# A normalization factor sent to all partitions through memory instead of through TensorE

### Which function is being tuned?

```python
def rms_norm(x, g):
    xf = x.astype(jnp.float32)
    y = xf * lax.rsqrt(jnp.mean(xf * xf, axis=-1, keepdims=True) + RMS_EPS)
    return (y * g.astype(jnp.float32)).astype(x.dtype)

h = rms_norm(x, g_pre)                      # x: (1, 2048, 1024) float32
z = jnp.einsum('bsd,dp->bsp', h, w_in) + b_in
qa, ka, va, ga, qf, kf, vf, gf, fz, ma, mb = split_columns(z)
ya = swa_sink_attention(qa, ka, va, sinks, rel_bias) * silu(ga)
yb = forgetting_attention(qf, kf, vf, log_sigmoid(fz)) * silu(gf)
merged = sigmoid(ma) * (ya @ w_br_a) + sigmoid(mb) * (yb @ w_br_b)
out = x + rms_norm(merged @ w_out, g_post)
```

### What was edited?

From the fifth piece on (`FIRST` is 4), the reciprocals are stored to a row in device memory, and loaded back as a row broadcast to 128 partitions into the tile that held the diagonal. Both transfers are issued by GpSimd. The steps `ss` (the matmul of ones) and the diagonal are gone for these pieces, and `norm` moves one job later. In memory the factors of a two-tile piece lie interleaved, so VectorE reads them with a stride of two.

```diff
         def stages(p):
-            return [("sq", p), ("root", p), ("ss", p), None, ("hilo", p)]
+            if p < FIRST:
+                return [("sq", p), ("root", p), ("ss", p), None, ("hilo", p)]
+            return [("sq", p), ("root", p), ("row", p), ("norm", p), ("hilo", p)]
...
-            elif stage and stage[0] != "ss":
+            elif stage and stage[0] not in ("ss", "norm"):
                 add(stage)
             add(("evac", j))
+            if stage and stage[0] == "norm":
+                add(stage)
...
+    r_dram = nc.dram_tensor("factor_rows", [len(PIECES), PW], F32, kind="Internal").ap()
...
+                elif st[0] == "root" and st[1] >= FIRST:            
+                    p = st[1]
+                    n = tiles_before(p)
+                    pool.wait_ge(inverted, p - FIRST + 1)
+                    with nc.allow_non_contiguous_dma(reason="two factors of a partition"):
+                        pool.dma_start(r_dram[p, 0:piece_width(p)].rearrange("(q i) -> q i", q=P),
+                                       rms[:, 1, n:n + len(PIECES[p])]).then_inc(factors_stored, 16)
+                elif st[0] == "row":
+                    p = st[1]
+                    pool.wait_ge(factors_stored, 16 * (p - FIRST + 1))
+                    pool.wait_ge(normed_h, KT * p)
+                    if p == FIRST:
+                        pool.wait_ge(projected, plan.job_no["ss", FIRST - 1] + 1)
+                    pool.dma_start(diag[:, 0:piece_width(p)], r_dram[p:p + 1, 0:piece_width(p)].to_broadcast([P, piece_width(p)])).then_inc(factors_loaded, 16)
...
                     dve.wait_ge(rooted, p + 1)
+                    if p >= FIRST:
+                        dve.reciprocal(rms[:, 1, tiles], rms[:, 1, tiles]).then_inc(inverted, 1)
+                        continue
...
-                    dve.wait_ge(projected, plan.job_no["ss", p] + 1)
+                    if p < FIRST:
+                        dve.wait_ge(projected, plan.job_no["ss", p] + 1)
+                        inverse = job_bank(("ss", p))[:, 0:w].rearrange("p (i n) -> p i n", n=P)
+                    else:
+                        dve.wait_ge(factors_loaded, 16 * (p - FIRST + 1))
+                        inverse = diag[:, 0:w].rearrange("p (n i) -> p i n", n=P)
```

More of the change, by code:

```diff
@@ L534, in build @@
         diag_made = sem("diag_made")
+        inverted = sem("inverted")
+        factors_stored = sem("factors_stored")
+        factors_loaded = sem("factors_loaded")
         normed_h = sem("normed_h")
@@ L1191, in _ @@
                     dve.wait_ge(x_loaded[p % 2], 16 * sum(len(PIECES[x]) for x in range(p % 2, p + 1, 2)))
-                    inverse = job_bank(("ss", p))[:, 0:w].rearrange("p (i n) -> p i n", n=P)
                     for k in range(KT):
```

### What does the profiler show before the change?

One profiled execution on the slowest core, in us unless ns is written; L12 is line 12 of the kernel. 1 busy time (PEld: TensorE's weight loads), 2 busy tenths in 40 slices (PEclk: granted clock), 3 DMA queues, 4 the chain that ended last, 5 costly groups with the idle time before them and its releaser, 6 DMA issues.

```text
span 395.6 us, 8148 instructions; the slowest of 8 cores (394.1 to 395.6 us)
## 1 busy us (share of the span) xinstructions
PE 365.3 (92%) x3097; PEld 282.9 (72%) x3097; DVE 258.3 (65%) x666; ACT 210.8 (53%) x445; POOL 85.7 (22%) x98
## 2 busy tenths in 40 slices
PE   0488899999999999999999899999999999899994
PEld 0276788646886468874588678888898988786651
DVE  2645887237363635552237577998899898677775
ACT  2664954725553444623225375666777668364623
POOL 1157700400422040402020014422222212100000
PEclk9999999999999999999999999999999999999998
DMA  7998779160265231110140437877756728757002
GB/s 202 322 335 275 211 246 314 56 212 17 97 207 162 106 100 60 56 53 2 22 60 8 139 132 211 215 212 208 196 148 194 172 101 261 273 176 276 28 0 106
DMA packets 18351, 61.04 MB, mean 154 GB/s; under 512 B 2026, under 2 KB 3594, under 8 KB 18314
## 3 DMA queue, kind: packets, MB, share of 16 engines
q1 hardware_dynamic: 18314, 60.53, 49.5%
HBM read 59.24 MB, written 1.28 MB: 153 GB/s over the span
## 4 chain that ended last, share of the span: by engine, by line
PE 71%; DVE 11%; DMA 8%; ACT 3%; issue 3%; POOL 2%; SPq 1%; DVEq 0%
PE bank L1409 33%; PE bank L1402 19%; DMA w_stage<-w_p 6%; PE bank L1382 5%; PE bank L1502 4%; PE bank L1439 3%; PE bank L1487 3%; DMA w_stage_early<-w_v 2%; DVE w_ring L1183 2%; DVE scores_odd L1257 1%; DVE probs_t L1293 1%; PE bank L1464 1%; POOL wk L876 1%; ACT w_ring L995 1%; PE bank L1368 1%
## 5 line engine op out<-in xcount | busy, mean ns | idle before, releaser
L1409 PE MATMUL bank<-h_own,w_ring 128*128 128x256 f16 (+1 forms) x792 | 93.0, 274 | 1.6 <-issue 1.6
L1409 PEld LDWEIGHTS bank<-h_own,w_ring 128*128 128x128 f16 x792 | 76.3, 98 | 12.5 <-issue 1.7
L1402 PE MATMUL bank<-wv,h_chunks 128*128 128x260 f16 x672 | 76.6, 274 | 0.0
L1409 PE MATMUL bank<-h_chunks,wk 128*128 128x512 f16 (+1 forms) x384 | 74.1, 352 | 0.0
L1402 PEld LDWEIGHTS bank<-wv,h_chunks 128*128 128x128 f16 x672 | 65.7, 98 | 9.7
L1409 PEld LDWEIGHTS bank<-h_chunks,wk 128*128 128x128 f16 x384 | 37.5, 98 | 34.0
L1183 DVE SCALAR_TENSOR_TENSOR w_ring<-w_stage,w_ring 128x1024 f16<-128x1024 f32 x42 | 51.7, 1232 | 7.5 <-ACT w_ring L995 6.2
L1109 DVE SCALAR_TENSOR_TENSOR keys<-bank,bias,keys 64x512 f16<-64x512 f32 (+1 forms) x40 | 25.7, 643 | 42.3 <-ACT keys L934 41.8
L934 ACT ACTIVATE keys<-bank,bias 64x512 f16<-64x512 f32 (+1 forms) x40 | 23.9, 597 | 46.2 <-PE bank L1409 45.9
L866 POOL TENSOR_SCALAR w_ring<-w_stage 128x1024 f16<-128x1024 f32 x19 | 21.2, 1118 | 86.8 <-PE bank L1409 85.0
L1051 ACT ACTIVATE probs_t<-bank 128x512 f16<-128x512 f32 x40 | 23.6, 590 | 25.3 <-PE bank L1487 25.3
(11 more groups left out here) (163 smaller groups left out, 548.2 us busy)
## 6 DMA issues: line engine op xcount, KB each, us to landing
w_stage<-w_p SPq DMA_DIRECT2D x44, 512.0 KB, 5.4
x_stage<-x_tiles SPq DMA_DIRECT2D x17, 512.0 KB, 6.3
x_rows_early<-x_natural SPq DMA_DIRECT2D x9, 512.0 KB, 7.9
c_row<-forget_c SPq DMA_DIRECT2D x8, 576.0 KB, 5.3
x_rows<-x_natural SPq DMA_DIRECT2D x8, 512.0 KB, 9.2
w_out_stage<-w_p SPq DMA_DIRECT2D x8, 512.0 KB, 6.1
c_row<-forget_c SPq DMA_DIRECT2D x8, 448.0 KB, 5.5
w_stage_early<-w_v SPq DMA_DIRECT2D x2, 520.0 KB, 10.4
```

The source lines that it names most:

```text
L1402: ins = pe.matmul(dst[:, 0:2 * VP], h_of(c, a)[:, k, t * P:(t + 1) * P], wv16[:, b, k, 2 * g * VP:2 * (g + 1) * VP], **flags)
L1409: ins = pe.matmul(dst[:, 0:n_cols], w[a][:, k, :], h_of(c, b)[:, k, 0:n_cols], **flags)
```

### How long did it take before?

| | before |
|---|---|
| time, median of 3 | 399.74 us |
| profiled execution, time | 397.29 us |
| its span, slowest core | 395.6 us |
| busy: TensorE, VectorE, ScalarE, GpSimd | 92%, 65%, 53%, 22% |
| TensorE matmul of ones (L1368), all ten pieces | 20 records, 6.3 us busy |
| VectorE multiplies of x (L1195), all pieces | 80, 29.0 us, 435 ns each |
| GpSimd subtraction (L845) | 5 at 4,073 ns |
| landing of a load of x, of c_row (median) | 6.3 us, 5.3 to 5.5 us |
| longest weight load in the chain that ended last | 13.55 us, from 329.29 us |
| granted TensorE clock over the run | 0.996 to 0.999 on all cores |

### What was expected?

TensorE was taken to bound the stretch from 75 to 190 us. From 399.74 us, 2.4 for the matmuls of ones came off and 0.2 for a wait at the sixth piece was added: 397.5 us, range 395.5 to 400.5.

### Did it help?

Slower: a run takes 12.4% more time than it did.

The changed kernel took 448.94 us (median of 4 runs, 448.04 to 449.91), the kernel before 399.50 us beside it: a ratio of 1.124, 95% interval 1.121 to 1.128. It is 49 us slower, and the forecast of 397.5 us with its range of 395.5 to 400.5 missed it.

A forecast was written before the change was run, and what follows sets the result against it.

The forecast's parts named there:

- TensorE alone bounded this stretch: From 75 to 190 us the chain of waits is TensorE's alone, with no wait for another engine in it.
- the matmuls of ones: On TensorE's path: 0.43 us for each of five two-tile pieces, 0.22 for the last, 2.4 us to be saved.
- other side: Transfers of 13.55 us each stall GpSimd and VectorE; three pieces cost TensorE about 4 us each; 409 to 410 us, chance 0.05.
- should mostly arrive in time: Store and load between root and multiplies: some 10 us for both, against landings of 6.3 (x) and 5.3 us (c_row).
- The saving of 2.4 us: Six matmuls of ones leave TensorE's path, which sets the end: five times 0.43 and once 0.22 us.
- the sixth piece as the tightest place: Tiles 9 and 10: subtraction ends near 109.2 us, TensorE needs it at 110.63 or up to 0.9 earlier; wait counted 0.2.

### Why was the prediction wrong?

**What it had right.** TensorE alone bounded this stretch in the kernel before, with no wait, and the matmuls of ones were on its path. The order of the new work (store, load, multiplies one job later) and the way in which lateness would spread, GpSimd and VectorE stalling in order, were named. That way was the "other side" of the forecast, with a chance of 0.05.

**The step that failed** is that the store of the factors and the load that brings them back "should mostly arrive in time", so that they were put at nothing in the sum. The prediction gave them some 10 us between a piece's root and its multiplies, and took as their landings those of big loads, 6.3 us for 512 KB of x and 5.3 for c_row. Even these, one after the other, are 11.6 us and do not fit. It gave the store no price of its own, although no row of the kernel before shows a store of this shape: 128 pieces of 8 bytes that lie side by side in 1 KB of memory. Measured on core 2 of the changed kernel, the store landed in 11.9 us (median of six, 7.5 to 13.7) and the load in 7.3 (up to 12.9), one after the other; for one piece 21.9 us passed from the store's issue to the first multiply. VectorE waited 65.8 us for the factors, and TensorE 33.8 us, nearly all for banks, where before it waited not at all.

**The main cause** of the 49 us is this round trip through memory, and above all a store that lands late. With the store left out and a constant row loaded the kernel took 400.5 us instead of 448.9. Within it, what makes the store late is that its pieces lie side by side. With the constant load kept, and the pieces moved 512 bytes apart, the same number, size, queue and wait, the time fell from 438.0 to 403.6 us (the one execution with all cores at a high clock); on cores with a high clock alone, from 414 to 419 down to 396 to 403. The store's median landing over all cores fell from 10.2 to 5.5 us, and 64 bytes did the same. Most of this went out of the time between the last data packet and the landing: 4.5 and 3.5 us at the median in two executions side by side, 0.5 apart. Issued by ScalarE instead of GpSimd, side by side, the store landed in 9.4 us at the median instead of 11.2, and the kernel took 443.9 us, so the engine that issues has a small part at most. The further cost of reading the written row is measured only as the difference between the changed kernel and the 438.0 us with the constant load, 11 us on the whole and some 27 on cores with a high clock; its mechanism stays open.

The Trainium skill, "DMA: Bandwidth & Descriptors" (Specifications), says that below 512 bytes a DMA engine reads, modifies and writes. The traces agree that such stores can be dear, and narrow it: 8-byte pieces 64 bytes apart landed in 5.5 us at the median, side by side in 10.2.

**The price of a stall.** The other side was priced at 409 to 410 us, as half of the six pieces costing 4 us each. It assumed transfers of 27 us, more than came (some 20), and a cost of 12 us; 49 came. The waits themselves were priced too low: on core 2 five stalls of 2.1 to 12.4 us, 33.8 us with a last short one. And two terms were missing. The clock fell to 1.2 instead of 2.4 GHz in each of these five stalls and for the first matmuls behind it: 0.89 of full speed on average between 60 and 245 us, where it was 1.00, and 12.2 us more for the matmuls behind the stalls. And the store slows transfers around it: loads of 512 KB of weights landed in 10.3 us instead of 3.6, of rows in 16.7 instead of 8.6. Nobody was seen to wait for those, but the load of the factors is such a neighbour too: with the same store and nobody waiting for it, a constant load landed in 11.4 us instead of 7.2 (medians on one core), and cores with a high clock still ended some 11 us later than with no store. The same page of the Trainium skill (Queues, rings and completion order) says that a transfer's count is raised only after every earlier write of that DMA engine, across its queues. That fits the late landings of loads that share the engines, though no run here shows it in isolation.

**The saving of 2.4 us.** With no store and a constant row loaded the kernel should have shown it, and took 1.006 times the kernel before. The matmuls were saved (a core with 1.1 us of waiting in this stretch ended at 393.5 us, before 394.1 to 395.6), but the prediction looked at the sixth piece as the tightest place. It was the seventh: GpSimd issues its load only after the sixth piece's subtraction and a copy of queries, right behind the loads of x, it lands 10.1 us later, VectorE waits 7.0 us and TensorE 3.5. The four banks covered half of that stall, not all, and the clock, at 0.50 behind it, cost another 2.7 us.

### What carries over to other kernels?

Price a transfer by its shape: how many pieces, of what size, and how near to each other they land. A store of a column of single numbers into one short row is a bad case: with its pieces 64 bytes apart, the median landing went from 10.2 to 5.5 us, and that of the last store from 7 to 16 down to 1.8. No run here read such a spaced row back, so what the load would then cost is not shown. A round trip through memory to turn a column into a row has two landings in series, and shares the DMA engines with whatever bulk load was asked for just before, so the slot must hold their sum at its slowest (up to 22.6 us here on core 2, from the store's issue to the load's landing), not one median. And 0.43 us of matmuls per piece on the bound engine were the cheaper way: here TensorE, never waiting, kept a clock of 1.00, which its stalls brought to 0.89.

### What did the runs show of the hardware?

- A store of 128 pieces of 4 bytes, side by side in 512 bytes, landed in 7.1 to 15.8 us (two executions with a constant load, eight cores each); 64 bytes apart in 1.7 to 1.8 us; one piece of 772 bytes in 1.5 to 1.6 us. The time lies between the last data packet and the landing, 13.5 us in one that landed after 14.9, 0.4 in one that landed after 1.8. The issuing queue made a difference of 1.8 us at the median (9.4 against 11.2).
- A store of 1 KB, its pieces side by side, slows loads of 512 KB that run beside it: rows from 8.6 to 12.7 us without anybody waiting for the store.
- The granted clock fell from 1.00 to 0.50 in each of five stalls of TensorE, of 2.1 to 12.4 us, and was back at 1.00 after its matmuls had run again.
- Granted clock of 0.81, between the two levels of 1.2 and 2.4 GHz: with the store side by side and a constant load, in all seven executions some cores fell to it for about 150 us and then came back to full speed, and some did with the pieces apart too, while the kernel before, timed beside six of them, stayed at 0.99 or more in seven executions, and with no store all 80 cores of ten did at 0.98 or more. The low cores were some 20 us longer (406 against 428 us in one execution). In the profiled execution of the changed kernel two of eight cores had it, and were no longer than the others by more than 6 us.
